# Cross attention and the choice of experts by halves of the tokens, with the expert rows of the first half between the units of the second

## The chip, the cores and the metric

The kernel runs on one core of one Trainium2 chip. The metric is the device time in microseconds. A core has TensorE (PE, with its weight loads as PEld), VectorE (DVE), ScalarE (ACT), GpSimd (POOL) and SyncE (SP, which here only issues DMAs), and 16 DMA engines.

## The reference, cut to what matters

512 tokens of width 1024 pass a state-space layer, a windowed attention and a hybrid layer (all untouched by the change), then a cross attention to 256 memory tokens and a layer of 16384 experts.

```
# cross attention, 4 heads of 256; h = rmsnorm(x), m = rmsnorm(mem)
q = h @ wq;  k, v = split(m @ wkv)
x = x + softmax(q k^T / 16) v @ wo
# experts: 8 heads, 16 experts a head, so 128 a token
q = rmsnorm(x) @ wq                          # 8 heads, 2 halves of 128
sc = einsum('thpd,hpnd->thpn', q, sub_keys)  # 128 scores a half
top_v, top_i = top_k(sc, 16)
best_v, pos = top_k(top_v[0] + top_v[1], 16) # of 256 sums a head
ids = 128 * top_i[0] + top_i[1] at pos;  gate = softmax(best_v)
wgt = gate * gelu(u_table[ids] . h)
x = x + sum(wgt * v_table[ids]);  out = rmsnorm(x)
```

Every token thus reads 128 rows of u and v, 8 KB together: 537 MB for 512 tokens.

## The kernel before, in words

Tokens lie on the 128 partitions in TT = 4 tiles. The stages run one behind the other: mamba, attention, hybrid, cross_attention (L2039), peer (L2230). Each stage is made of blocks; a block has one instruction stream for each engine, and all engines meet at its end.

**Weights.** A weight unit is 128x1024 numbers (512 KB). SyncE streams the units in order into a ring of four (stream_weights, L158). A product in full precision is made of three passes over a high and a low part. The parts of a unit are made either on GpSimd alone (split_weights, L179: L196 the high part, L199 the low) or the high part on ScalarE (high_weight, L208) and the low part on GpSimd (low_weights, L216; L220). There is room for the parts of two units, so high_weight(u) waits until unit u-2 has been used. TensorE takes a unit either by column (L243: 24 matmuls, moving operand as wide as the tokens) or in tokens_out (L252: 6 matmuls of 512 columns for each tile of tokens).

**Cross attention.** cross_in (L2053): norm of the tokens and of the memory (NormTurn, L286: squares, mean, root, a diagonal, turned on TensorE, high part on ScalarE, low on VectorE), then 8 units of q over 512 tokens, 8 of k over 256 memory tokens, 8 of v. cross_core (L2130): 8 steps (tile, pair of heads) of scores, maximum, exponential, scaling, turning, then the product with v. project_and_add (L853): 8 units of the output product for four tiles, added to the residual.

**Choice.** peer_in (L2354): norm, 16 units of queries for four tiles, the scores against the keys, and on VectorE the top 16 of each (best_16, L2333) for three tiles, two units at a time. Choice.vector (L2277) makes from them the 64 expert numbers of one part (a tile has two parts, PARTS = 8); part 0 is chosen in the middle of peer_in, the others, and the fourth tile's top 16, between the expert rows.

**Experts.** peer_experts (L2477): for each of the 4x128 slots GpSimd issues one indirect DMA (L2532) that brings, for the 128 tokens of a tile, the token's u and v row, 1 MB together, called a row here. ROWS = 16 rows have a buffer; GROUP = 4 rows are handled together: VectorE makes the dot products with u (L2547), ScalarE the gelu (L2579), VectorE the weights (L2552), ScalarE a diagonal matrix of each (L2586), TensorE adds diagonal times v to the tile's banks (L2609: a matmul stands in the trace as two instructions, so a row has four). TensorE's last use of a row (row_used) frees its buffer for the next indirect DMA. The streams are loops (Fori). LastNorm (L2615) closes each tile.

Of the kernel before, what the change touches and what calls it, by code (L numbers as in the profile page):

```python
# [26 lines left out]
P = 128  # L27
SEQ = 512
# [5 lines left out]
UNIT = 1024  # L34

# [53 lines left out]
class Machine:  # L89
# [45 lines left out]

    def steps(self, eng, sem):

        return Steps(eng, sem, self.steps_at.get(id(sem), 0))
# [19 lines left out]
def stream_weights(m, sp, n):  # L158


# [3 lines left out]
    total = w.shape[0]  # L164
# [6 lines left out]
    if n <= 0:  # L171
        return
    with sp.Fori(0, n // RING) as i:
        for s in range(RING):
            sp.wait_ge(m.w_split, i * RING + (u0 - RING + s + 1))
            sp.dma_start(m.ring[:, s, :], w[i * RING + (u0 + s)]).then_inc(m.w_loaded[s], 16)
# [38 lines left out]

def low_weights(m, pool, n):  # L216

    for u in range(m.split, m.split + n):
        pool.wait_ge(m.w_high, u + 1)
        pool.tensor_tensor(m.parts[:, u % 2, 1, :], m.ring[:, u % RING, :], m.parts[:, u % 2, 0, :], ALU.subtract)\  # L220
            .then_inc(m.w_split, 1)
    m.split += n
# [29 lines left out]
def tokens_out(m, pe, chunks, kt, lhs, tiles, done, before_bank, bank_of):  # L252


    for c in range(chunks):
        for kk in range(kt // 2):
# [15 lines left out]
            mm.then_inc(m.w_used, 1)  # L272

# [11 lines left out]

class NormTurn:  # L286

    def __init__(self, m, c, name, src, turned, gain, tiles, width, banks):
# [4 lines left out]
        self.squares = c.enter_context(nc.sbuf_tensor(name + "_squares", [P, tiles, width], F32))  # L296
# [11 lines left out]
    def vector(self, dve, step):  # L308
# [13 lines left out]
    def scalar_rstd(self, act):  # L322
# [3 lines left out]
    def tensor(self, pe):  # L326
        pe.wait_ge(self.diag_ready, self.tiles)
        for k in range(self.width // P):
# [5 lines left out]
            mm.then_inc(self.turned_in_bank, 1)  # L334

    def scalar_turned(self, act):
# [5 lines left out]
    def vector_turned(self, dve):  # L342
        for k in range(self.width // P):
            dve.wait_ge(self.high_ready, k + 1)
            dve.scalar_tensor_tensor(self.turned[1][:, k, :], self.banks[k % len(self.banks)][:, 0:self.tiles * P], self.gain(k),  # L345
                                     self.turned[0][:, k, :], ALU.mult, ALU.subtract).then_inc(self.turned_ready, 1)

# [1682 lines left out]
def copy_columns(m, act, n, u0, free, dst, banks, width):  # L2030

    act.sem_inc(free, RING)
    with act.Fori(0, n // RING) as i:
        for b in range(RING):
            act.wait_ge(m.w_used, i * RING + (u0 + b + 1))
            act.activation(dst[:, i * RING + b, :], banks[b][:, 0:width], ACT.Copy).then_inc(free, 1)


def cross_attention(m):  # L2039
    nc = m.nc  # L2040
    with ExitStack() as c:
        sb = lambda n, s, d=F32: c.enter_context(nc.sbuf_tensor(n, s, d))
        q_ch = sb("xa_q", [P, DT, SEQ])
        k_ch = sb("xa_k", [P, DT, MEM])
        v_tok = sb("xa_v", [P, MT, D])
        cross_in(m, q_ch, k_ch, v_tok)
        o_ch = [sb(f"xa_o_{x}", [P, DT, SEQ], F32R) for x in ("high", "low")]
        cross_core(m, q_ch, k_ch, v_tok, o_ch)
        with ExitStack() as c2:
            project_and_add(m, c2, "xa_out", None, o_ch, DT, None, None)  # L2050


def cross_in(m, q_ch, k_ch, v_tok):  # L2053
    nc, ins = m.nc, m.ins
    with ExitStack() as c:
# [4 lines left out]
        h = [sb(f"xa_h_{x}", [P, DT, SEQ], F32R) for x in ("high", "low")]  # L2060
# [714 lines left out]
```

## Time and profile before

| | us |
|---|---|
| median of 3 runs | 3060.78 (3060.56 to 3067.02) |
| profiled execution, span from first to last instruction | 3059.1 |
| PE / DVE / POOL / ACT busy | 2439.3 / 1600.6 / 1514.5 / 608.5 |
| from the first instruction of cross attention to the first gather | 1379.0 to 1750.3 |
| from the first gather to the end | 1750.3 to 3059.1 |

The page gives no other time of the profiled execution than its span; the median of the runs stands 1.7 us above it. In the timeline a line gives the start, the length, engine, line of the code, operation, output and inputs, how many instructions were merged, and in brackets the idle time before them with what ended it.

### The profile page before, as it was taken

To read this page: it belongs to the slowest core of one execution; us is meant where nothing else is said; L and a number is where in the kernel's file an instruction comes from. 1 tells how busy PE (TensorE), PEld (TensorE's weight loads), DVE (VectorE), ACT (ScalarE), POOL (GpSimd) and SP (SyncE) were. 2 spreads that over 40 slices of the span, in tenths; PEclk is the share of its full clock that TensorE was granted. 3 is DMA by queue.
4 is the path that set the end of the run, shared out by engine and by line. 5 is a ranking of instruction groups with operands and counts; after the bars stand their busy time and mean duration, and the time that the engine had idled before them with its cause. 6 is when DMAs were issued, how large, how long until landed. Compare 5 with 4: busy or idle time off the path is not lost. (4 is left out here: it accounts for less than half of the span.)

```text
span 3059.1 us, 30918 instructions
## 1 busy us (share of the span) xinstructions
PE 2439.3 (80%) x9336; PEld 1609.0 (53%) x9336; DVE 1600.6 (52%) x3273; ACT 608.5 (20%) x1482; POOL 1514.5 (50%) x1075
## 2 busy tenths in 40 slices
PE   7999678798879979667888668686877868786776
PEld 6887567687768839556767523232323333332332
DVE  1255792324431548642116875756666575757554
ACT  2111241114321220012312111111212121212111
POOL 5775545472257721244445445464555545454552
PEclk9999789898889979889999879898998989898999
DMA  3332002221113300012312199999999999999997
GB/s 121 97 96 76 1 7 62 62 90 35 31 60 96 96 1 1 7 55 69 110 56 84 59 422 422 422 422 421 412 422 422 422 409 422 421 422 411 422 421 304
DMA packets 103709, 641.76 MB, mean 210 GB/s; under 512 B 12609, under 2 KB 12993, under 8 KB 37953
## 3 DMA queue, kind: packets, MB, share of 16 engines
q0 software_dynamic: 73728, 536.90, 42.3%
q1 hardware_dynamic: 29888, 103.72, 10.7%
q8 instruction: 47, 0.77, 0.1%
q14 instruction: 46, 0.37, 0.0%
HBM read 638.48 MB, written 2.10 MB: 209 GB/s over the span
## 5 line engine op out<-in xcount | busy, mean ns | idle before, releaser
L2609 PE MATMUL bank<-peer_rows,peer_diag 128*128 128x512 f32 x2048 | 972.0, 634 | 320.3 <-ACT peer_diag L2586 320.2
L2609 PEld LDWEIGHTS bank<-peer_rows,peer_diag 128*128 128x128 f32 x2048 | 406.9, 203 | 886.1 <-issue 481.5
L2547 DVE CUSTOM_DVE_ANT_0 peer_rows<-peer_rows,peer_h_tok 128x1024 f32<-128x1024 f32 x512 | 620.3, 1224 | 442.7 <-DMA peer_rows<-in_peer_uv,peer_at 439.6
L2532 POOL DMA_INDIRECT peer_rows<-in_peer_uv,peer_at x512 | 606.2, 1184 | 281.7 <-issue 118.0
L196 POOL TENSOR_TENSOR w_parts<-ring,zero 128x1024 fp32r<-128x1024 f32 x164 | 314.7, 1919 | 487.6 <-PE bank L265 167.6
L199 POOL TENSOR_TENSOR w_parts<-ring,w_parts 128x1024 fp32r<-128x1024 f32 x164 | 400.6, 2443 | 29.3 <-POOL w_parts L196 29.3
L2579 ACT ACTIVATE peer_acts<-peer_dots 128x4 f32<-128x4 f32 x128 | 26.3, 206 | 932.9 <-DVE peer_dots L2547 932.9
L2522 POOL COPY peer_at<-peer_ids 128x4 uint32 x128 | 39.7, 310 | 336.4 <-PE bank L2609 335.5
L2586 ACT ACTIVATE peer_diag<-ident,peer_weight 128x128 f32<-128x128 f32 x512 | 163.9, 390 | 48.4 <-DVE peer_weight L2552 45.9
L247 PE MATMUL bank<-ssm_h_high,w_parts 128*128 128x512 f32 x512 | 158.0, 389 | 1.0 <-ACT ssm_z_gate L570 1.0
L247 PEld LDWEIGHTS bank<-ssm_h_high,w_parts 128*128 128x128 f32 x512 | 96.1, 188 | 21.2 <-issue 1.4
L450 DVE TENSOR_SCALAR ssm_acc<-bank,cols 128x512 f32<-128x512 f32 x32 | 25.9, 810 | 154.8 <-PE bank L247 154.8
L265 PE MATMUL bank<-w_parts,att_h_high 128*128 128x512 f32 x320 | 98.5, 389 | 1.6 <-DVE att_h_low L345 1.6
L247 PE MATMUL bank<-ssm_h_low,w_parts 128*128 128x512 f32 x256 | 99.6, 389 | 0.0
L247 PE MATMUL bank<-hyb_h_high,w_parts 128*128 128x512 f32 x320 | 98.8, 389 | 1.0 <-ACT hyb_gate L1338 1.0
L247 PE MATMUL bank<-peer_h_high,w_parts 128*128 128x512 f32 x256 | 82.0, 394 | 1.8 <-DVE peer_h_low L345 1.8
L265 PE MATMUL bank<-w_parts,ssm_y_high 128*128 128x512 f32 x256 | 80.8, 397 | 1.6 <-DVE ssm_y_low L345 1.6
L265 PE MATMUL bank<-w_parts,ssm_h_high 128*128 128x512 f32 x256 | 79.0, 390 | 1.6 <-DVE ssm_h_low L345 1.6
L452 DVE TENSOR_SCALAR hyb_acc<-bank,cols 128x512 f32<-128x512 f32 x20 | 15.0, 751 | 110.7 <-PE bank L247 110.7
L265 PEld LDWEIGHTS bank<-w_parts,att_h_high 128*128 128x128 f32 x320 | 60.0, 188 | 14.1 <-DVE att_h_low L345 1.8
L247 PEld LDWEIGHTS bank<-hyb_h_high,w_parts 128*128 128x128 f32 x320 | 60.1, 188 | 13.9 <-issue 1.4
L720 POOL TENSOR_TENSOR ssm_cut<-upto,ssm_a 128x512 f32<-128x512 f32 x32 | 40.6, 1271 | 46.2 <-PE bank L742 46.2
(570 smaller groups left out, 3864.2 us busy)
## 6 DMA issues: line engine op xcount, KB each, us to landing
ring<-in_weights SPq DMA_DIRECT2D x180, 512.0 KB, 3.5
peer_rows<-in_peer_uv,peer_at POOLq DMA_INDIRECT x512, 26.8
resid<-in_x SPq DMA_DIRECT2D x1, 2048.0 KB, 7.7
out<-resid SPq DMA_DIRECT2D x4, 512.0 KB, 7.8
xa_mem<-in_mem SPq DMA_DIRECT2D x1, 1024.0 KB, 5.1
peer_keys<-in_peer_keys SPq DMA_DIRECT2D x1, 1024.0 KB, 7.3
ssm_o_gain<-in_rows SPq DMA_DIRECT2D x1, 512.0 KB, 3.4
att_o_gain<-in_rows SPq DMA_DIRECT2D x1, 512.0 KB, 3.3
```

What stands on the lines that cost most here:

```text
L196: pool.tensor_tensor(high, m.ring[:, s, :], zeros, ALU.add).then_inc(m.w_high, 1)
L199: pool.tensor_tensor(low, m.ring[:, s, :], high, ALU.subtract).then_inc(m.w_split, 1)
L247: mm = pe.matmul(out, m.parts[:, s % 2, a, k * P:(k + 1) * P], rhs[b][:, k, :], start=(k == 0 and (a, b) == PASSES[0]), stop=(k == DT - 1 ...
L265: mm = pe.matmul(bank_of(c, t)[:, :], lhs[a][:, k, t * P:(t + 1) * P], m.parts[:, u % 2, b, (k % 2) * 512:(k % 2 + 1) * 512], start=(k == ...
L450: step(dve.tensor_scalar(half, bank[:, :], tap(3), shift, ALU.mult, ALU.add))
L720: pool.tensor_tensor(cut[:, i % 2, :, :], m.upto[:, :].rearrange("p (o l) -> p o l", o=1).broadcast_to([P, HPG, P]), a[:, ch, g * HPG:(g + ...
L2522: pool.tensor_copy(at[:, g, :], ids[:, t, bass.ds(i * ROWS + (begin + GROUP * g), GROUP)])\
L2532: pool.indirect_dma_start(rows[:, s, :], None, ins["peer_uv"], bass.IndirectOffsetOnAxis(ap=at[:, g, r:r + 1], axis=0))\
L2547: dot = dve.tensor_tensor_reduce(rows[:, s, 0:D], rows[:, s, 0:D], h_tok[:, t, :], 1.0, 0.0, ALU.mult, ALU.add, dots[:, g, r:r + 1])
L2579: act.activation(acts[:, g, :], dots[:, g, :], ACT.Gelu).then_inc(acts_ready, 1)
L2586: act.activation(diag[:, d, :], m.ident[:, :], ACT.Copy, scale=weight[:, g, r:r + 1])\
L2609: mm = pe.matmul(m.banks[2 * t + half][:, :], diag[:, s % (2 * GROUP), :], rows[:, s, D + half * 512:D + (half + 1) * 512], start=False, s ...
```

## The change

The tail of the kernel is cut in two halves of two tiles (PAIR = 256 tokens). In order: cross_memory (norm, k and v of the memory, once); cross(0) and peer_in(0) for the first half; then choose(1), cross(1), choose(2), choose(3), peer_in(1) for the second half, each with the object `experts` passed in as `x`; then finish. Units of wq, wo and of the query weights are streamed and split a second time for the second half (AGAIN = 32 units). In all these blocks the high parts are made on ScalarE and the low parts on GpSimd.

`experts` hands out its work in steps. Every engine's stream calls it at set places, and call h of each engine belongs together: GpSimd issues the fetch of a group (three groups ahead: AHEAD = 3, fetched at the end of peer_in(0)), VectorE makes the weights of group h-1 and the dots of group h, ScalarE the diagonals of group h-1 and the gelu of group h, TensorE the sums of group h-1. A group is now 2 rows, and 8 rows have a buffer. The steps are 12 in cross_q, 9 in the core, 8 in the output product, 21 in peer_in(1) and 8 in each of the three choose: 74 of 256 before finish. The part chosen within peer_in(0), part 0, comes behind its fourth pair; parts 4 to 7 are chosen in finish. The four tiles' sums share banks 6 and 7. The streams of the tail have no loops except SyncE's.

```diff
+AGAIN = 32
+PAIR_T = 2
+PAIR = PAIR_T * P
...
+def tail(m):
...
+        cross_memory(m, k_ch, v_tok)
+        cross(m, 0, k_ch, v_tok, NONE)
+        experts = Experts(m, c, h_tok, choice)
+        peer_in(m, 0, h_tok, choice, NONE, experts)
+        choose(m, choice, 1, experts)
+        cross(m, 1, k_ch, v_tok, experts)
+        choose(m, choice, 2, experts)
+        choose(m, choice, 3, experts)
+        peer_in(m, 1, h_tok, choice, experts, None)
+        finish(m, choice, experts)
...
+        @block.gpsimd
+        def _(pool):
+            low_weight(m, pool, u0)
+            low_weight(m, pool, u0 + 1)
+            x.gpsimd(pool, NORM_STEPS)
+            for k in range(DT):
+                if k + 2 < DT:
+                    low_weight(m, pool, u0 + k + 2)
+                x.gpsimd(pool)
+        @block.tensor
+        def _(pe):
+            norm.tensor(pe, x)
+            pe.wait_ge(norm.turned_ready, DT)
+            for k in range(DT):
+                pe.wait_ge(m.w_split, u0 + k + 1)
+                if k >= 4:
+                    pe.wait_ge(q_copied, k - 3)
+                column(m, pe, u0 + k, h, bank(k)).then_inc(m.w_used, 1)
+                x.tensor(pe)
+        @block.vector
+        def _(dve):
+            step = m.steps(dve, m.dve_step)
+            norm.vector(dve, step, x)
+            norm.vector_turned(dve, step, x)
+            x.vector(dve, step, DT)
+            m.keep(step)
+        @block.scalar
+        def _(act):
+            norm.scalar_sums(act)
+            high_weight(m, act, u0)
+            high_weight(m, act, u0 + 1)
+            norm.scalar_rstd(act, x)
+            norm.scalar_turned(act, x)
+            for k in range(DT):
+                if k + 2 < DT:
+                    high_weight(m, act, u0 + k + 2)
+                act.wait_ge(m.w_used, u0 + k + 1)
+                act.activation(q_ch[:, k, :], bank(k), ACT.Copy).then_inc(q_copied, 1)
+                x.scalar(act)
...
+                x.tensor(pe)
+            pe.wait_ge(turn_copied, N)
...
+                if j % 2:
+                    mm.then_inc(out_done, 1)
+                    x.tensor(pe)
...
                mul.then_inc(p_ready, 1)
+                x.vector(dve, step)
+            x.vector(dve, step)
...
+ROWS = 8
+GROUP = 2
...
+PER_PART = PART * TOPK
+CHOICE_STEPS = 8
...
        for r in range(n):
            last = dve.max(out_v(r)[:, eight], of(r))
        step(last)
+        x.vector(dve, step)
...
+    def scalar(self, act, k, x):
         t, at = self.slots(k)
+        x.scalar(act, 4)
...
+            low_weight(m, pool, u0)
+            low_weight(m, pool, u0 + 1)
+            x.gpsimd(pool, NORM_STEPS)
+            for k in range(HP + 1):
+                if k + 2 < HP:
+                    low_weight(m, pool, u0 + k + 2)
+                x.gpsimd(pool)
+            if begin:
+                begin.gpsimd(pool, AHEAD)
...
+            for k in range(HP + 1):
+                if k < HP:
+                    pe.wait_ge(m.w_split, u0 + k + 1)
+                    if k >= 2:
+                        pe.wait_ge(q_copied, k - 1)
+                    column(m, pe, u0 + k, h, q_bank(k)).then_inc(m.w_used, 1)
+                if k >= 1:
+                    j = k - 1
+                    pe.wait_ge(q_copied, j + 1)
+                    if j >= 4:
+                        pe.wait_ge(scores_copied, j - 3)
+                    for t in range(PAIR_T):
+                        mm = pe.matmul(sc_bank(j)[:, t * KEYS:(t + 1) * KEYS], q[:, j % RING, t * P:(t + 1) * P],
+                                       keys[:, j, :], start=True, stop=True)
+                    mm.then_inc(scores_done, 1)
+                x.tensor(pe)
...
+                if begin and k == HP // 2 + 3:
+                    choice.scalar(act, 0, NONE)
...
+            def pair(p):
+                s = (2 * p) % RING
+                dve.wait_ge(scores_copied, 2 * p + 2)
+                best_16(dve, step, 2 * PAIR_T, lambda r: sc[:, s + r // PAIR_T, r % PAIR_T, :],
+                        lambda r: sc2[:, r // PAIR_T, r % PAIR_T, :], lambda r: top[:, r // PAIR_T, r % PAIR_T, :],
+                        lambda r: top_i[:, r // PAIR_T, r % PAIR_T, :])
...
+            for k in range(HP + 1):
+                if k >= 2 and k % 2 == 0:
+                    pair(k // 2 - 1)
+                x.vector(dve, step)
+                if begin and k == HP // 2:
+                    dve.wait_ge(choice.count_made, 1)
+                    choice.vector(dve, step, 0, scratch, NONE)
...
+GROUPS_ALL = TT * SLOTS // GROUP
+GROUPS_TILE = SLOTS // GROUP
+GROUPS_PART = PER_PART // GROUP
+AHEAD = 3
+STEPS_ALL = GROUPS_ALL + 2
...
+    def gpsimd(self, pool, n=1):
+        for _ in range(n):
+            g = self.fetched
+            self.fetched += 1
+            if g >= GROUPS_ALL:
+                continue
+            t, first = divmod(g * GROUP, SLOTS)
+            if first % PER_PART == 0:
+                pool.wait_ge(self.choice.ids_ready, 2 * t + first // PER_PART + 1)
+            for r in range(GROUP):
+                j = g * GROUP + r
+                if j >= ROWS:
+                    pool.wait_ge(self.row_used, j - ROWS + 1)
+                pool.indirect_dma_start(self.rows[:, j % ROWS, :], None, self.m.ins["peer_uv"],
+                                        bass.IndirectOffsetOnAxis(ap=self.choice.ids[:, t, first + r:first + r + 1], axis=0))\
+                    .then_inc(self.loaded[j % ROWS], 16)
...
+    def vector(self, dve, step, n=1):
+        for _ in range(n):
+            h = self.dve_at
+            self.dve_at += 1
+            if h >= GROUPS_TILE + 1 and h % GROUPS_TILE == 1:
+                self.vector_sum(dve, step, h // GROUPS_TILE - 1)
+            if h >= GROUPS_TILE + 2 and h % GROUPS_TILE == 2:
+                self.vector_last(dve, h // GROUPS_TILE - 1)
+            if 1 <= h <= GROUPS_ALL:
+                g = h - 1
+                t, first = divmod(g * GROUP, SLOTS)
+                dve.wait_ge(self.acts_ready, g + 1)
+                dve.tensor_tensor(self.weight[:, g % 4, :], self.acts[:, g % 4, :],
+                                  self.choice.gates[:, t, first:first + GROUP], ALU.mult).then_inc(self.weight_ready, 1)
+            if h < GROUPS_ALL:
+                for r in range(GROUP):
+                    j = h * GROUP + r
+                    s = j % ROWS
+                    dve.wait_ge(self.loaded[s], 16 * (j // ROWS + 1))
+                    dot = dve.tensor_tensor_reduce(self.rows[:, s, 0:D], self.rows[:, s, 0:D], self.h_tok[:, j // SLOTS, :],
+                                                   1.0, 0.0, ALU.mult, ALU.add, self.dots[:, h % 4, r:r + 1])
+                dot.then_inc(self.dots_ready, 1)
...
+    def scalar(self, act, n=1):
+        for _ in range(n):
+            h = self.act_at
+            self.act_at += 1
+            if 1 <= h <= GROUPS_ALL:
+                g = h - 1
+                act.wait_ge(self.weight_ready, g + 1)
+                for r in range(GROUP):
+                    j = g * GROUP + r
+                    if j >= 2 * GROUP:
+                        act.wait_ge(self.row_used, j - 2 * GROUP + 1)
+                    act.activation(self.diag[:, j % (2 * GROUP), :], self.m.ident[:, :], ACT.Copy,
+                                   scale=self.weight[:, g % 4, r:r + 1]).then_inc(self.diag_ready, 1)
+            if h < GROUPS_ALL:
+                act.wait_ge(self.dots_ready, h + 1)
+                act.activation(self.acts[:, h % 4, :], self.dots[:, h % 4, :], ACT.Gelu).then_inc(self.acts_ready, 1)
...
+    def tensor(self, pe, n=1):
+        for _ in range(n):
+            h = self.pe_at
+            self.pe_at += 1
+            if not 1 <= h <= GROUPS_ALL:
+                continue
+            for r in range(GROUP):
+                j = (h - 1) * GROUP + r
+                slot = j % SLOTS
+                pe.wait_ge(self.diag_ready, j + 1)
+                if slot == 0 and j > 0:
+                    pe.wait_ge(self.sum_taken, j // SLOTS)
+                for half in range(2):
+                    mm = pe.matmul(self.m.banks[6 + half][:, :], self.diag[:, j % (2 * GROUP), :],
+                                   self.rows[:, j % ROWS, D + half * 512:D + (half + 1) * 512],
+                                   start=(slot == 0), stop=(slot == SLOTS - 1), skip_group_check=True)
+                mm.then_inc(self.row_used, 1)
...
+def finish(m, choice, experts):
+    nc = m.nc
+    turns = []
+    h, part = experts.dve_at, TT + 0
+    while h <= STEPS_ALL:
+        if part < PARTS and h >= GROUPS_PART * (part - 1) - CHOICE_STEPS - AHEAD - 8:
+            turns.append(part)
+            part, h = part + 1, h + CHOICE_STEPS
+        else:
+            turns.append(None)
+            h += 1
+    with ExitStack() as c:
+        scratch = c.enter_context(nc.sbuf_tensor("peer_scratch_last", [P, 3, PART * TOPK * TOPK], F32))
...
```

## Rows read from the trace of the kernel before

**Rows 1.** Page, part 2: GB/s moved in forty slices of the span
```profile
GB/s 121 97 96 76 1 7 62 62 90 35 31 60 96 96 1 1 7 55 69 110 56 84 59 422 422 422 422 421 412 422 422 422 409 422 421 422 411 422 421 304
```

**Rows 2.** Waits from 1752 us on: waiter, releaser, us, times, longest
```profile
DVE peer_rows L2547 <- DMA peer_rows<-in_peer_uv,peer_at: 439.6, 381, 7.9
```

**Rows 3.** Timeline: start of cross attention, first gather, first and last dot
```profile
1378.99 1.23 DVE L311 CUSTOM_DVE_ANT_0 xa_norm_squares<-resid 128x1024 f32<-128x1024 f32 x1 [1.19 <-PEq L129]
...
1750.35 1.16 POOL L2532 DMA_INDIRECT peer_rows<-in_peer_uv,peer_at  x1 [0.98 <-POOL peer_at L2522]
...
1756.09 1.23 DVE L2547 CUSTOM_DVE_ANT_0 peer_rows<-peer_rows,peer_h_tok 128x1024 f32<-128x1024 f32 x1 [7.86 <-DMA peer_rows<-in_peer_uv,peer_at]
...
3040.67 1.23 DVE L2547 CUSTOM_DVE_ANT_0 peer_rows<-peer_rows,peer_h_tok 128x1024 f32<-128x1024 f32 x1 [1.25 <-DMA peer_rows<-in_peer_uv,peer_at]
```

**Rows 4.** Page, part 6: the memory tokens' DMA, KB each, us to landing
```profile
xa_mem<-in_mem SPq DMA_DIRECT2D x1, 1024.0 KB, 5.1
```

**Rows 5.** Timeline: the four-tile norm ahead of the queries
```profile
1604.95 1.23 DVE L311 CUSTOM_DVE_ANT_0 peer_norm_squares<-resid 128x1024 f32<-128x1024 f32 x1 [1.69 <-PEq L129]
...
1606.11 2.91 DVE L311 CUSTOM_DVE_ANT_0 peer_norm_squares<-resid 128x1024 f32<-128x1024 f32 x1
...
1626.74 0.49 PE L247 MATMUL bank<-peer_h_high,w_parts 128*128 128x512 f32 x1 [1.83 <-DVE peer_h_low L345]
```

**Rows 6.** Timeline of ScalarE: high parts and copies of k's columns
```profile
1459.46 1.06 ACT L213 ACTIVATE w_parts<-ring 128x1024 fp32r<-128x1024 f32 x1 [6.92 <-PE bank L247]
1460.43 0.36 ACT L2118 ACTIVATE xa_k<-bank 128x256 f32<-128x256 f32 x1
1462.34 1.06 ACT L213 ACTIVATE w_parts<-ring 128x1024 fp32r<-128x1024 f32 x1 [1.55 <-PE bank L247]
...
1466.37 1.06 ACT L213 ACTIVATE w_parts<-ring 128x1024 fp32r<-128x1024 f32 x1 [2.71 <-PE bank L247]
```

**Rows 7.** Timeline: high parts at the v units; one low part
```profile
1493.63 1.06 ACT L213 ACTIVATE w_parts<-ring 128x1024 fp32r<-128x1024 f32 x1 [2.77 <-PE bank L265]
1496.53 1.06 ACT L213 ACTIVATE w_parts<-ring 128x1024 fp32r<-128x1024 f32 x1 [1.84 <-PE bank L265]
1500.37 1.06 ACT L213 ACTIVATE w_parts<-ring 128x1024 fp32r<-128x1024 f32 x1 [1.80 <-PE bank L265]
...
1460.60 2.42 POOL L220 TENSOR_TENSOR w_parts<-ring,w_parts 128x1024 fp32r<-128x1024 f32 x1 [4.16 <-ACT w_parts L213]
```

**Rows 8.** Timeline: one step of the attention core, and its products
```profile
1512.85 0.69 DVE L2186 TENSOR_REDUCE xa_stat<-bank 128x2 f32<-128x512 f32 x1 [105.85 <-PE bank L2159]
1515.03 0.62 DVE L2191 TENSOR_SCALAR xa_p<-xa_p,xa_stat 128x256 f32<-128x256 f32 x2
...
1516.20 1.89 PE L2159 MATMUL bank<-xa_k,xa_q 128*128 128x256 f32 x8
1535.98 14.00 PE L2176 MATMUL bank<-xa_pt,xa_v 128*128 128x512 f32 x32 [0.69 <-ACT xa_pt L2214]
```

**Rows 9.** Timeline of VectorE: the choice of part 0, one top-k pair
```profile
1689.35 2.79 DVE L2288 TENSOR_TENSOR peer_scratch<-peer_top_v 128x1024 f32<-128x1024 f32 x1 [0.21 <-DVE peer_top_f L2466]
...
1711.62 1.26 DVE L2342 MAX8 peer_top<-peer_sc 128x8 f32<-128x128 f32 x6
...
1720.52 1.26 DVE L2342 MAX8 peer_top<-peer_sc 128x8 f32<-128x128 f32 x6 [0.23 <-ACT peer_sc L2433]
```

**Rows 10.** Timeline: one group of four rows, weight to sums
```profile
2209.38 0.16 DVE L2552 TENSOR_TENSOR peer_weight<-peer_acts,peer_gates 128x4 f32<-128x4 f32 x1 [0.27 <-ACT peer_acts L2579]
2209.66 1.28 ACT L2586 ACTIVATE peer_diag<-ident,peer_weight 128x128 f32<-128x128 f32 x4 [0.31 <-DVE peer_weight L2552]
2210.11 7.13 PE L2609 MATMUL bank<-peer_rows,peer_diag 128*128 128x512 f32 x16 [1.94 <-ACT peer_diag L2586]
```

**Rows 11.** Windows of queries and experts: PE, PEld, DVE, ACT, POOL, clock, DMA
```profile
1627.00:1735.00 108.00, 102.15 (x512) 86.47 (x511) 78.56 (x394) 21.66 (x50) 61.68 (x28) 0.99 0.15 49
2000.00:2400.00 400.00, 309.04 (x652) 129.39 (x650) 254.91 (x560) 72.15 (x211) 207.71 (x203) 0.91 1.01 420
```

More of the change, by code:

```diff
@@ L170, in stream_weights @@
         u0, n = RING, n - RING
[L171 to L176, printed above, removed]
+    while n > 0:
+        back = 0 if u0 < total - AGAIN else AGAIN
+        some = n if back else min(n, total - AGAIN - u0)
+        with sp.Fori(0, some // RING) as i:
+            for s in range(RING):
+                sp.wait_ge(m.w_split, i * RING + (u0 - RING + s + 1))
+                sp.dma_start(m.ring[:, s, :], w[i * RING + (u0 - back + s)]).then_inc(m.w_loaded[s], 16)
+        u0, n = u0 + some, n - some
 def split_weights(m, pool, n):
@@ L2027, with cross_memory @@
 MT = MEM // P
[L2030 to L2039, printed above, removed]
+def tail(m):
     nc = m.nc
     with ExitStack() as c:
[L2042 to L2053, printed above, removed]
+        h_tok = c.enter_context(nc.sbuf_tensor("peer_h_tok", [P, TT, D], F32))
+        choice = Choice(m, c)
+        k_ch = c.enter_context(nc.sbuf_tensor("xa_k", [P, DT, MEM], F32))
+        v_tok = c.enter_context(nc.sbuf_tensor("xa_v", [P, MT, D], F32))
+        cross_memory(m, k_ch, v_tok)
[8 more added lines that the diff above has]
+        finish(m, choice, experts)
+MT = MEM // P
+def cross_memory(m, k_ch, v_tok):
     nc, ins = m.nc, m.ins
@@ L2330, in scalar, with best_16 @@
            .then_inc(self.soft_out, 1)
[L2333 removed]
+        x.scalar(act, CHOICE_STEPS - 4)
+def best_16(dve, step, n, values, left, out_v, out_i, x=NONE):
     for pick in range(2):
@@ L2343, in best_16 @@
         step(last)
-        if hold is not None:
-            dve.sem_inc(hold, 1)
+        x.vector(dve, step)
         for r in range(n):
@@ L2351, in best_16, with choose, _, peer_in @@
         step(last)
-def peer_in(m, h_tok, choice):
+        x.vector(dve, step)
+def choose(m, choice, k, x):
+    nc = m.nc
+    with ExitStack() as c:
+        scratch = c.enter_context(nc.sbuf_tensor(f"peer_scratch{k}", [P, 3, PART * TOPK * TOPK], F32))
+        block = c.enter_context(nc.Block(no_gpsimd_drain=True))
+        @block.vector
+        def _(dve):
+            step = m.steps(dve, m.dve_step)
+            choice.vector(dve, step, k, scratch, x)
+            m.keep(step)
+        @block.scalar
+        def _(act):
+            choice.scalar(act, k, x)
+        @block.tensor
+        def _(pe):
+            x.tensor(pe, CHOICE_STEPS)
+        @block.gpsimd
+        def _(pool):
+            x.gpsimd(pool, CHOICE_STEPS)
+def peer_in(m, half, h_tok, choice, x, begin):
     nc, ins = m.nc, m.ins
+    t0 = PAIR_T * half
     with ExitStack() as c:
-        sb = lambda n, s, d=F32: c.enter_context(nc.sbuf_tensor(n, s, d))
-        sem = lambda n: m.sem(c, n)
-        h = [sb(f"peer_h_{x}", [P, DT, SEQ], F32R) for x in ("high", "low")]
+        sb = lambda n, s, d=F32: c.enter_context(nc.sbuf_tensor(f"{n}{half}", s, d))
+        sem = lambda n: m.sem(c, f"{n}{half}")
+        h = [sb(f"peer_h_{y}", [P, DT, PAIR], F32R) for y in ("high", "low")]
         m.open_parts(c)
@@ L2444, in _ @@
             step = m.steps(dve, m.dve_step)
-            norm.vector(dve, step)
-            norm.vector_turned(dve)
+            def pair(p):
[4 more added lines that the diff above has]
+                        lambda r: top_i[:, r // PAIR_T, r % PAIR_T, :])
+                dve.sem_inc(sc_free, 2)
+                for j in range(2):
+                    dve.tensor_copy(choice.top_v[:, :, 2 * p + j, :], top[:, j, :, :])
+                    last = dve.tensor_copy(choice.top_f[:, :, 2 * p + j, :], top_i[:, j, :, :])
+                step(last)
@@ L2502, in peer_experts @@
-        scratch = [m.ring[:, s, 0:PART * TOPK * TOPK] for s in range(3)]
-        last_norm = LastNorm(m, c, m.ring[:, 3, :], h_tok, row_used)
+        self.m, self.h_tok, self.choice = m, h_tok, choice
+        self.rows = sb("peer_rows", [P, ROWS, 2 * D])
+        self.dots = sb("peer_dots", [P, 4, GROUP])
+        self.acts = sb("peer_acts", [P, 4, GROUP])
+        self.weight = sb("peer_weight", [P, 4, GROUP])
+        self.diag = sb("peer_diag", [P, 2 * GROUP, P])
+        self.gain = sb("last_gain", [P, D])
```

589 lines of the change are left out of this document (272 added, 317 removed).

## The prediction

> **What bounds the kernel now.** I read first the row of bytes moved over the slices of the span. The reader sees two kernels: twenty-three slices in which the DMA engines move 1 to 121 GB/s, and then sixteen at 409 to 422 and a last one of 304 [rows 1]. In the second part VectorE waits 439.6 us for expert rows, 381 times [rows 2]: the gathers end last there, and no faster engine would help. The first dot starts at 1756.09 and the last, 511 rows later, at 3040.67 [rows 3]: 2.514 us for a row. So the end is the start of the gathers, plus 512 rows, plus a tail of 18.4 us (3059.1 less 3040.7). The change can win only by starting the gathers sooner than 1750.3, and loses all the time in which, once begun, they don't run at full rate.
>
> **Part A, up to the first step of the experts.** Cross attention starts at 1379.0 [rows 3].
>
> Memory: its DMA lands after 5.1 us [rows 4], then the norm. The four-tile norm took 21.8 us from first square to first column [rows 5]; with two tiles and shorter turns I take 12.5 (bounds 10 and 15). At the norm's start there is a contention: one square takes 1.23 us and the next, beside GpSimd's parts, 2.91 [rows 5]; I leave it inside the 12.5. The Trainium skill, page "SBUF — State Buffer", section "Who interferes with whom", says that a VectorE instruction with two inputs in SBUF and a GpSimd one that reads SBUF exclude each other for a whole instruction; the trace agrees (1.23 and 2.91). By it each dot that meets a low part in the new blocks would wait up to one low part, which speaks against the change; the slack below swallows it, so that the sum stays the same.
> A column unit of 256 is pinned by the parts: high parts start at 1459.46, 1462.34, 1466.37 [rows 6], so a unit takes TensorE 2.88 and two units take 6.91. Eight: 3 x 6.91 + 2 x 2.88 = 26.5. Two-tile token units go by 6.74 a pair, 2.9 on TensorE [rows 7], so eight take 26. Memory: 5 + 12.5 + 26.5 + 27 with the last copies, plus 2 for the first parts = 73.
>
> cross(0): norm 12.5, q 27, core 23 (first scores 2; the eight steps lie between 1512.85 and 1535.98, so four are 11.6; the products took 14.0 for 512 columns [rows 8], half of it 7; last copies 2.5), output 3.7 for the first parts and 26 + 1, changes of block 2.3 = 95.5.
>
> peer_in(0): norm 12.5; a unit is 2.88 and some 0.5 for the scores (four instructions of half the columns of those in rows 8), 3.4. VectorE comes to the choice after nine units and its fourth pair: 30.6 + 6.3; the choice took 22.3 (1689.35 to 1711.6), and a pair of six rows 8.90 [rows 9], of which some 1.2 a row and 1.5 fixed, so 6.3 for four rows. Four pairs follow: 12.5 + 30.6 + 6.3 + 22.3 + 25.2 + 2 = 99. A ends at 1379 + 73 + 95.5 + 99 = 1646.5, bounds 1630 and 1670. The gathers' start moves forward by some 103 us. That is all that can be won.
>
> **Part B, the second half with 74 steps between.** Full rate would be 148 rows x 2.514 = 372 us. What a step costs is the point. The order in each stream chains it: ScalarE can make the diagonals of a step only after the unit's high part and copy, which wait for TensorE to end that unit's columns; TensorE adds the group only after that, and starts the next unit after that. Four rows took TensorE 7.13 us, and it began 0.45 after ScalarE's first diagonal [rows 10]: two rows 3.42 (8 x 0.43).
> - q unit: high part 0.97 and copy 0.36 [rows 6], 0.1, diagonal 0.45, rows 3.42, columns 2.88: 8.2. Eight less the last high parts: 64. The norm with four steps inside: 26 (rows 4 x 3.42, roots, turning). cross_q 91 with its change of block.
> - core step: scores 1.89, maximum to scaled 2.8 (1512.85 to 1515.65) [rows 8], then only VectorE's weight, diagonal 0.5, rows 3.42, waits 0.4: 9.0. Four, and a last of 5.2; the products 14.00 for 32 instructions of 512, at half width 1.8 a step, with copy, diagonal and rows 6.4, four times: 25.6. Core 69.
> - output unit: 0.1 + 0.97 + 0.45 + 3.42 + 2.8 = 7.7; eight, with 3.7 ahead and the additions: 66.
> - peer_in(1): an odd unit is q's with the scores' copy, 8.55. At an even one VectorE first waits for that copy, runs the pair (6.3), and only then makes the weights for which the diagonals wait: 1.8 + 0.25 + 6.3 + 0.2 + 0.45 + 3.42 + 2.88 = 15.3. Seven even 107, eight odd 68, first and last 20, norm 26, end 3: 224.
> - choose: VectorE's 18 (22.3 less some 4 for operations stretched beside GpSimd, as the first: 2.79 [rows 9] where such a one else takes 1.23), 8 x 3.0 for weights and dots: 42, with block 43; three: 129.
> B = 91 + 69 + 66 + 224 + 129 = 579, or 7.8 a step, 207 over full rate. GpSimd's two issues a group (1.16 each [rows 3]) and the low part (2.42 [rows 7]) come to some 5 us and fit in 8.2; a fetch waits behind a low part, a low part behind a fetch that waits for TensorE's last use of a buffer, and neither is late within 8.2. The 32 units streamed again, 0.52 MB each at 422 GB/s, are 40 us of DMA time; in B the queues have 200 us to spare, so nothing, but 40 if B ran at full rate. Eight more blocks end in a meeting of all engines, 1.2 to 1.7 us of idle time each at those before [rows 3, 5], which the sums above hold at about 1. Loops become straight code, for which the trace shows no price; I take nothing, up to 10 us. Tile 0's sums are taken out of banks 6 and 7 before TensorE may begin tile 1: two additions, some 2 us, hidden by the buffers in C and not in B.
>
> The low end of B is 412 (372 + 40); TensorE's own work is 377 (74 x 3.42, and 124 for columns, core and norms). The high end, with every low part on the chain (32 x 2.42 = 77) and TensorE at the experts' clock (9% of 377, 34), is 690. I stand near my chain, since it is read from the program's order.
>
> Clock: the queries ran at a granted clock of 0.99, so nearly always at 2.4 GHz, the experts at 0.91, in part at 1.2 [rows 11]. B mixes columns, rows and pauses, say 0.95: 5% of 377 us, half of it hidden: 10.
>
> **Part C, finish.** The dots of 182 groups are left, of which three are on their way. Nine us until the next row lands, 357 rows x 2.514 = 897, a tail of 15 (18.4 less two rows of TensorE): 921. Eight buffers are enough if a buffer's own latency is below 8 x 2.514 = 20.1: issue to first dot was 5.8 [rows 3], its neighbour 2.5, dot, gelu, weight, diagonal, sum 4.3: 12.6. Bounds 900 (rows at full rate from the first us on, a shorter tail) and 945. Parts 4 to 7 cost VectorE 18 each, between steps where it uses 3.0 of 5.0: hidden; were they not, 20 us.
>
> Sum: 1646.5 + 579 + 10 + 921 = 3156.5; with 1.7 for what the median has over the span, 3158 us, slower by 97 (3.2%). Said otherwise: won 103 at the start, lost 207 to the chained steps.
>
> **Rivals.**
> Overlap holds: the engines' queues let the chains slide over one another and a step costs what its busiest resource does. For it: VectorE, ScalarE and GpSimd are under 5 us a step. Against: the copy and the diagonals of a unit stand behind the wait for that same unit in one stream. B = 412, C as above: 1646.5 + 412 + 921 + 1.7 = 2981. The change wins when the mean step is under (3059 - 1646 - 921)/74 = 6.65 us.
> Half of it: steps of some 6.7, as when the pairs hide and the clock stays full while A is also short by 15: about 3060.
> Finish starves: eight buffers don't keep the queue full, for a latency under load that this trace, with sixteen and 422 GB/s, can't show. Half a microsecond a group is 91 us: 3250.
>
> **How the numbers follow.** Forecast 0.72; its own range is 3085 to 3225: A 20 either way, C 20, and B 50 less where a copy or a pair overlaps more than the order says, 60 more where low parts reach the chain; not all at once, overlap 0.12, half 0.08, starving 0.08. Under 0.2% (6 us) can't be told from none. Faster: 0.12 + 0.03; same 0.03; slower 0.72 + 0.02 + 0.08 = 0.82. The range 3040 to 3225 leaves out overlap, starving and the edges, 0.2.
>
> **What would show it.** First expert dot near 1648 and, in B, 200 to 300 GB/s where full rate is 422; TensorE waiting for the diagonals some 2 us at an odd unit and 8 at an even one; about 15 us from an even unit of peer_in(1) to the next; 422 GB/s in finish. I am wrong if B takes under 490 us, if the first dot stands after 1700, or if finish falls under 410 GB/s.

## The result, and the profile after

After: 3176.66 us median of 4 runs (3172.97 to 3181.36); before, on the same chip: 3062.28 (3060.56 to 3067.02). The ratio is 1.0373 (95% interval 1.0355 to 1.0390): 114 us slower. Forecast were 3158 us, 97 slower, with a range of 3085 to 3225. The profiled execution has a span of 3172.8 us.

The page's first part and its forty slices of GB/s and granted clock, kernel after:

```profile
span 3172.8 us, 29686 instructions
...
PEclk9999889898899889799979899988999999999999
...
GB/s 123 93 99 61 1 21 72 56 98 1 60 74 94 45 1 8 27 106 93 127 192 369 240 297 361 391 209 166 318 421 422 421 420 422 411 421 422 422 421 322
```

Against [rows 1] the reader sees three stretches instead of two. The gathers begin two slices sooner; then come eight slices, the new blocks, at 166 to 391 GB/s, none of them full; then finish, at 411 to 422 as the experts had before. Where the first and last dot stand, one line's own view (shortest, median and longest duration in ns, then the first and last start):

```profile
L2733 DVE CUSTOM_DVE_ANT_0 peer_rows<-peer_rows,peer_h_tok x512: 1210/1225/3382, 1647.1 to 3158.1; 128x1024 f32<-128x1024 f32 x171
```

The dots begin at 1647.1 instead of 1756.1 and end at 3158.1 instead of 3040.7 [rows 3]: 109 won, 226 lost between. The stages of that loss, by windows (length, then busy time and instructions of PE, PEld, DVE, ACT and POOL, granted clock, DMA share, GB/s). They are choose(1), cross_q(1), the core, the output product, choose(2) with choose(3), peer_in(1), and finish. From the fourth window on the limits lie 2 to 7 us behind the blocks' own ends, which are 1861, 1926, 2011 and 2249.5:

```profile
1647.00:1685.70 38.70, 27.03 (x56) 10.87 (x56) 34.46 (x83) 9.31 (x25) 16.79 (x15) 0.87 0.83 327
1685.70:1780.00 94.30, 74.08 (x317) 46.74 (x318) 46.76 (x74) 27.03 (x65) 47.09 (x31) 0.93 0.87 330
1780.00:1863.00 83.00, 58.83 (x157) 30.35 (x155) 33.02 (x73) 28.65 (x61) 20.64 (x21) 0.90 0.67 242
1863.00:1933.00 70.00, 56.03 (x164) 32.15 (x165) 37.95 (x59) 13.10 (x33) 38.51 (x24) 0.95 0.87 315
1933.00:2018.00 85.00, 65.75 (x128) 25.81 (x128) 74.75 (x171) 25.71 (x61) 43.78 (x34) 0.90 0.97 393
2018.00:2244.00 226.00, 146.00 (x639) 94.36 (x638) 104.30 (x404) 46.29 (x116) 75.90 (x55) 0.85 0.61 222
2244.00:3173.00 929.00, 694.78 (x1472) 271.75 (x1470) 556.04 (x1128) 182.43 (x569) 373.18 (x360) 0.98 0.99 409
```

No engine is busy for the whole of any of them; peer_in(1) is the worst, 226 us with TensorE busy for 146 and the DMA at 222 GB/s. So the time is in waits. The waits from 1647 to 2247 (waiter, releaser, us, times, longest):

```profile
POOL peer_rows L2710 <- PE bank L2792: 259.1, 108, 13.1
...
PE bank L2792 <- ACT peer_diag L2769: 183.0, 59, 24.7
...
ACT w_parts L221 <- PE bank L260: 127.3, 20, 8.0
ACT peer_diag L2769 <- DVE peer_weight L2726: 122.1, 47, 12.1
DVE peer_top L2487 <- ACT peer_sc L2618: 107.4, 8, 15.2
```

Read it from the top as one circle. The gathers wait for TensorE to free a row; TensorE waits for the diagonals; ScalarE, which makes them, waits for TensorE to use up a weight unit, and for the weights; VectorE, which makes those, waits for the scores.

The timeline of one q unit (kernel after) shows the first half of that circle:

```profile
1733.37 1.06 ACT L221 ACTIVATE w_parts<-ring 128x1024 fp32r<-128x1024 f32 x1 [6.33 <-PE bank L260]
1734.33 0.37 ACT L2232 ACTIVATE xa_q<-bank 128x256 f32<-128x256 f32 x1
1734.51 2.34 POOL L227 TENSOR_TENSOR w_parts<-ring,w_parts 128x1024 fp32r<-128x1024 f32 x1 [2.74 <-ACT w_parts L221]
1734.60 0.68 ACT L2769 ACTIVATE peer_diag<-ident,peer_weight 128x128 f32<-128x128 f32 x2
...
1735.04 5.40 PE L2792 MATMUL bank<-peer_rows,peer_diag 128*128 128x512 f32 x8 [1.77 <-ACT peer_diag L2769]
...
1735.40 1.46 DVE L2726 TENSOR_TENSOR peer_weight<-peer_acts,peer_gates 128x2 f32<-128x2 f32 x1 [4.56 <-ACT peer_acts L2773]
```

ScalarE idles 6.33 us until TensorE has ended the unit's columns, makes the high part and the copy, and only then the diagonals. TensorE idles 1.77 us in the meantime, and its next columns wait behind the rows. The weights for these diagonals had been made one step before.

The second half, at an even unit of the queries in peer_in(1):

```profile
2085.01 0.87 DVE L2487 MAX8 peer_top<-peer_sc 128x8 f32<-128x128 f32 x4 [14.07 <-ACT peer_sc L2618]
...
2090.80 0.16 DVE L2726 TENSOR_TENSOR peer_weight<-peer_acts,peer_gates 128x2 f32<-128x2 f32 x1
...
2091.00 0.69 ACT L2769 ACTIVATE peer_diag<-ident,peer_weight 128x128 f32<-128x128 f32 x2 [6.02 <-DVE peer_weight L2726]
2091.45 6.51 PE L2792 MATMUL bank<-peer_rows,peer_diag 128*128 128x512 f32 x8 [7.73 <-ACT peer_diag L2769]
```

VectorE sat idle for 14.07 us for these scores, with the operands of a 0.16 us multiplication ready. It ran the pair first (5.8 us), ScalarE waited 6.02 for the weight, and TensorE 7.73.

### The profile page after: what moved, and what is told of

Its sections match the earlier page's. It is cut to its first block and busy times, and to the rows that moved or that the text cites. A ratio compares the mean times of both kernels' runs of the same rounds, so it can differ in the third digit from the quotient of the medians.

```text
span 3172.8 us, 29686 instructions
## 1 busy us (share of the span) xinstructions
PE 2474.3 (78%) x9928; PEld 1635.1 (52%) x9928; DVE 1634.0 (51%) x3449; ACT 712.9 (22%) x1717; POOL 1429.0 (45%) x946
## 5 line engine op out<-in xcount | busy, mean ns | idle before, releaser
L2792 PE MATMUL bank<-peer_rows,peer_diag 128*128 128x512 f32 x2048 | 1000.0, 635 | 408.4 <-ACT peer_diag L2769 407.5
L2710 POOL DMA_INDIRECT peer_rows<-in_peer_uv,peer_ids x512 | 544.0, 1063 | 832.1 <-PE bank L2792 779.8
L204 POOL TENSOR_TENSOR w_parts<-ring,zero 128x1024 fp32r<-128x1024 f32 x132 | 253.0, 1917 | 353.0 <-PE bank L297 154.6
L207 POOL TENSOR_TENSOR w_parts<-ring,w_parts 128x1024 fp32r<-128x1024 f32 x132 | 321.5, 2436 | 23.6 <-POOL w_parts L204 23.6
L227 POOL TENSOR_TENSOR w_parts<-ring,w_parts 128x1024 fp32r<-128x1024 f32 x80 | 196.0, 2454 | 201.7 <-ACT w_parts L221 201.7
L2773 ACT ACTIVATE peer_acts<-peer_dots 128x2 f32<-128x2 f32 x256 | 51.8, 202 | 699.4 <-DVE peer_dots L2733 699.4
L221 ACT ACTIVATE w_parts<-ring 128x1024 fp32r<-128x1024 f32 x80 | 83.8, 1056 | 254.9 <-PE bank L260 183.3
L2726 DVE TENSOR_TENSOR peer_weight<-peer_acts,peer_gates 128x2 f32<-128x2 f32 x256 | 59.7, 233 | 107.7 <-ACT peer_acts L2773 99.1
L260 PE MATMUL bank<-peer_h_high,w_parts 128*128 128x256 f32 x512 | 106.1, 300 | 3.7 <-POOL w_parts L227 2.6
L2487 DVE MAX8 peer_top<-peer_sc 128x8 f32<-128x128 f32 x128 | 27.9, 280 | 120.8 <-ACT peer_sc L2618 120.1
L260 PEld LDWEIGHTS bank<-peer_h_high,w_parts 128*128 128x128 f32 x512 | 82.8, 194 | 9.3 <-issue 4.3
```

What stands on the lines that cost most here:

```text
L204: pool.tensor_tensor(high, m.ring[:, s, :], zeros, ALU.add).then_inc(m.w_high, 1)
L207: pool.tensor_tensor(low, m.ring[:, s, :], high, ALU.subtract).then_inc(m.w_split, 1)
L221: act.activation(m.parts[:, u % 2, 0, :], m.ring[:, u % RING, :], ACT.Copy).then_inc(m.w_high, 1)
L260: mm = pe.matmul(out, m.parts[:, s % 2, a, k * P:(k + 1) * P], rhs[b][:, k, :], start=(k == 0 and (a, b) == PASSES[0]), stop=(k == DT - 1 ...
L2710: pool.indirect_dma_start(self.rows[:, j % ROWS, :], None, self.m.ins["peer_uv"], bass.IndirectOffsetOnAxis(ap=self.choice.ids[:, t, first ...
L2726: dve.tensor_tensor(self.weight[:, g % 4, :], self.acts[:, g % 4, :], self.choice.gates[:, t, first:first + GROUP], ALU.mult).then_inc(sel ...
```

## The experiments

The theory: the loss comes from where the expert step stands in each engine's stream, behind the unit's own work, so that each step of 74 chains all engines. The rivals: the DMA traffic or the eight buffers limit it; or the mixed work costs what it costs, in any order. All ratios are to the kernel before on the same chip. The dots' first start, the queries' last columns and the last dot are from each profiled execution; they bound what lies between. Between the kernels they also shift with the stages ahead, which no experiment changes: the first columns of peer_in(0) stand at 1561.0 in after and, in the order of the table without e6, at 1571.1, 1558.5, 1566.4, 1563.1, 1569.9 and 1562.2. With that taken off, the last dot of e1 comes 56 us sooner than after's, and the medians say 55.

| kernel | median us (range) | ratio (95%) | first dot | last columns | last dot |
|---|---|---|---|---|---|
| after | 3176.7 (3173.0 to 3181.4) | 1.0373 (1.0355 to 1.0390) | 1647.1 | 2231.0 | 3158.1 |
| e1, weights before the pair | 3121.6 (3117.3 to 3128.7) | 1.0189 (1.0160 to 1.0218) | 1657.2 | 2190.6 | 3112.3 |
| e2, diagonals first in cross | 3148.0 (3144.8 to 3153.0) | 1.0286 (1.0256 to 1.0315) | 1644.5 | 2201.0 | 3128.4 |
| e3, both, and in the queries | 3074.3 (3061.6 to 3083.6) | 1.0026 (1.0006 to 1.0046) | 1652.5 | 2137.7 | 3059.5 |
| e4, no interleaving | 3178.9 (3175.5 to 3181.2) | 1.0382 (1.0352 to 1.0411) | 1882.1 | 1872.0 | 3160.9 |
| e5, e3 and the core | 3043.8 (3037.4 to 3054.0) | 0.9933 (0.9912 to 0.9955) | 1656.0 | 2113.0 | 3035.1 |
| e6, before with 8 rows | 3164.5 (3160.4 to 3170.0) | 1.0333 (1.0309 to 1.0357) | 1755.0 | | 3144.3 |
| e7, e5 and earlier steps | 3037.7 (3036.3 to 3044.0) | 0.9919 (0.9901 to 0.9937) | 1624.8 | 2122.4 | 3020.9 |

The kernel before had 3062.3 beside e1 to e4 and 3062.7 beside e5 to e7. The kernels e1, e2, e3 and e5 gather the same rows and stream the same units as after, with the same eight buffers and the same work on each engine; only the order differs. So what they win back was owed neither to the traffic nor to the buffers nor to the amount of work.

**e1.** VectorE's expert step is called ahead of the top-k pair.

```diff
             for k in range(HP + 1):
+                x.vector(dve, step)
                 if k >= 2 and k % 2 == 0:
                     pair(k // 2 - 1)
-                x.vector(dve, step)
```

> In the second half's query block VectorE does its expert step (weights of group h-1, dots of group h) before the top-k pair of an even unit, not behind it. Theory of the chained steps: the eight even steps fall from some 15.3 to 8.55 us, since ScalarE's diagonals no longer wait for the pair, so about 54 us less: 3123 us. Rival, TensorE's clock or the DMA queue sets the pace of the block: the order on VectorE is indifferent, 3170 to 3180 us.

55 us come back, from moving one call by one line. Three steps in a row of the queries in e1, TensorE's rows:

```profile
2092.82 3.70 PE L2792 MATMUL bank<-peer_rows,peer_diag 128*128 128x512 f32 x8 [1.60 <-ACT peer_diag L2769]
...
2101.43 3.70 PE L2792 MATMUL bank<-peer_rows,peer_diag 128*128 128x512 f32 x8 [1.59 <-ACT peer_diag L2769]
...
2110.03 3.70 PE L2792 MATMUL bank<-peer_rows,peer_diag 128*128 128x512 f32 x8 [1.59 <-ACT peer_diag L2769]
```

8.61 us from one to the next, even or odd. In after an even and an odd step take 25.7 together (six of them from 2051.67 to 2208.63, less 3 for tile 0's sum), in e1 17.2: 8.5 less. Seven or eight times that is 60 to 68, and from rows near the start of the block (2043.06 in after, 2058.38 in e1) to the first rows of finish (2250.18, 2203.71) e1 takes 62 us less. Of this 55 reach the median. It is the pair's length and the slow rows behind it, and shows the second half of the circle.

**e2.** ScalarE's expert step is called first in the loops of q and of the output product (the copy and the high part come behind it).

```diff
             for k in range(DT):
+                x.scalar(act)
                 if k + 2 < DT:
                     high_weight(m, act, u0 + k + 2)
                 act.wait_ge(m.w_used, u0 + k + 1)
                 act.activation(q_ch[:, k, :], bank(k), ACT.Copy).then_inc(q_copied, 1)
-                x.scalar(act)
```

> In the second half's q block and output block ScalarE does its expert step (diagonals, gelu) before the high part and the copy of a unit, so that TensorE finds the diagonals ready when the unit's columns end. The chained steps: 16 steps lose the wait of some 1.8 us each, and TensorE's rows of a step fall from 5.4 toward 3.4 us because it no longer pauses ahead of them: 28 us less by the wait alone (3149 us), up to 55 less with the clock (3122 us). Rival, the pace is set by the low parts on GpSimd or by the gathers: no change, 3170 to 3180 us.

29 us come back, at sixteen steps. TensorE's rows in the q loop of e2:

```profile
1729.62 3.59 PE L2792 MATMUL bank<-peer_rows,peer_diag 128*128 128x512 f32 x8
...
1735.92 3.59 PE L2792 MATMUL bank<-peer_rows,peer_diag 128*128 128x512 f32 x8
...
1742.23 3.59 PE L2792 MATMUL bank<-peer_rows,peer_diag 128*128 128x512 f32 x8
```

6.30 us a step instead of 8.33 or 10.03, no idle time ahead of the rows, and none of them slow. TensorE's own work is now what a q step costs: 3.42 for rows and 2.88 for columns. The 55 us that were thought possible with the clock did not come, since of the sixteen groups only two had been slow in after.

**e3.** e1 and e2 together, and ScalarE's step first in the queries too.

> Both changes of order together, and ScalarE's expert step first in the query block too. The chained steps: a unit of q costs TensorE's own 6.3 us, of output 6.3, of queries 6.9, so 54 + 28 + 28 = 110 us less than with the change: 3067 us. Rival, resources set the pace: 3170 to 3180 us. Between them, if another chain (VectorE's pair of 6.3 us beside two steps' dots) takes over: 3090 to 3110 us.

102 us come back, more than in e1 and e2 together (84), since the queries' units now lose ScalarE's chain as well: 18 us, where 28 was expected. The kernel stands 0.26% above before, hardly to be told from it. An even step in the queries of e3:

```profile
2118.21 0.87 DVE L2487 MAX8 peer_top<-peer_sc 128x8 f32<-128x128 f32 x4 [1.76 <-ACT peer_sc L2619]
...
2124.00 0.16 DVE L2726 TENSOR_TENSOR peer_weight<-peer_acts,peer_gates 128x2 f32<-128x2 f32 x1
2124.20 0.69 ACT L2769 ACTIVATE peer_diag<-ident,peer_weight 128x128 f32<-128x128 f32 x2 [6.02 <-DVE peer_weight L2726]
2124.65 0.30 PEld L2792 LDWEIGHTS bank<-peer_rows,peer_diag 128*128 128x128 f32 x2 [1.37 <-ACT peer_diag L2769]
```

ScalarE still waits 6.02 for a weight behind a pair, but TensorE only 1.2 to 1.4: its rows stand at 2109.70, 2116.55 and 2124.65, 6.85 and 8.10 apart. The step across a pair, 8.10 where 6.9 was expected, is what is missing.

**e4.** The second half's blocks get no expert steps; all rows are summed in finish.

```diff
-        choose(m, choice, 1, experts)
-        cross(m, 1, k_ch, v_tok, experts)
+        choose(m, choice, 1, NONE)
+        cross(m, 1, k_ch, v_tok, NONE)
```

(and so for choose 2, choose 3 and peer_in(1))

> The same two halves, with the weights streamed twice, but no expert step before the last block: the gathers (but for the first six rows) begin once the second half's queries are done. The chained steps: 1646 for the first half, then 56 + 95 + 75 for choices, cross attention and queries at their own pace, then 256 groups at 5.03 and a tail of 15: about 3160 us, so the interleaving as it stands is worth nothing. Rival, the interleaving gains and the price is the doubled weight units: this kernel then loses what was overlapped, some 100 us or more over the change: 3280 us.

The same as after within both intervals; the 3280 is out. The terms of the expectation add up to 3175, not to the 3160 that it gives, and 3179 was measured. Its first dot stands at 1882.1, so the second half's blocks alone take 235 us. With 148 rows at 2.514 us, 372, one behind the other they make 607; after, which mixes them, takes 602 (1647.1 to the last block's end at 2249.5). So the mixing, as it is ordered, hides next to nothing.

**e5.** e3, and in the attention core the expert step stands between the scores and the turning on TensorE, and first in each turn on VectorE and ScalarE.

```diff
                     mm.then_inc(scores_done, 1)
+                x.tensor(pe)
                 if i >= 1:
...
-                x.tensor(pe)
```

> Both changes of order, and the attention core too: TensorE adds the expert rows between the scores and the turning, VectorE and ScalarE do the expert step before the maximum and the exponential, and ahead of the products' copies. The chained steps: a core step falls from 10.5 us to some 6.7 (VectorE's weights, dots, maximum, scaling), a product step from 7.3 to 5.3: 23 us less than with both changes of order alone (3074): 3051 us, a little under the kernel before (3062). Rival, by now the gathers or TensorE's work set the pace: 3070 to 3078 us.

It beats before, by 0.67% (0.45 to 0.88). TensorE's rows at the steps of the scores in e5:

```profile
1778.45 3.60 PE L2792 MATMUL bank<-peer_rows,peer_diag 128*128 128x512 f32 x8
...
1783.61 3.60 PE L2792 MATMUL bank<-peer_rows,peer_diag 128*128 128x512 f32 x8
...
1789.21 3.60 PE L2792 MATMUL bank<-peer_rows,peer_diag 128*128 128x512 f32 x8
```

5.2 to 5.8 us a step, where after has 10.53; the products' steps take 5.16 instead of 7.34. Now ScalarE's change between gelu and exponential comes into the chain: a table load of 1.28 us stands at 1785.15, and the exponential starts behind it at 1786.44, 0.74 after VectorE had made its input. In after, the same loads ended while ScalarE waited for VectorE.

**e6.** The kernel before with ROWS = 8 and GROUP = 2, nothing else.

> The kernel before with 8 buffers and groups of 2 instead of 16 and 4. The theory that 8 buffers keep the queue full only while VectorE never leaves the rows for long: its seven choices of 18 us and four late top-16 of 9 us now empty the queue for some 12 and 4 us each: about 100 us more, 3160 us, with dips in the bytes moved at each choice and full rate between. Rival one, eight buffers are enough throughout: 3062 us. Rival two, eight are never enough: under 410 GB/s in every slice, 3250 us or more.

102 us slower, though eight buffers were enough in finish. The page's GB/s of e6:

```profile
GB/s 117 97 96 67 1 21 67 58 96 8 60 68 93 53 1 8 14 73 121 46 87 40 276 414 379 389 422 321 422 347 412 325 422 353 416 421 331 422 422 339
```

Between the dips it runs at 422 as well, with groups of two, so the smaller group is not the cause. In windows of 10 us seven deep dips are left, to 1 to 107 GB/s, as many as there are choices, and each starts 15 to 20 us behind the start of one. Each costs 14 to 18 us of gathers, where 12 were expected, and the late top-16 cost 2 at most, where 4 were. The seven dips add up to 108 us and so account for the 102. VectorE leaves the rows to choose a part, here the first time (VectorE's timeline of e6):

```profile
1774.35 0.08 DVE L2547 DVE_READ_ACCUMULATOR2_ANT peer_dots<- 128x1 f32 x1
...
1774.88 1.22 DVE L2288 TENSOR_TENSOR ring<-peer_top_v 128x1024 f32<-128x1024 f32 x1
...
1793.59 1.23 DVE L2547 CUSTOM_DVE_ANT_0 peer_rows<-peer_rows,peer_h_tok 128x1024 f32<-128x1024 f32 x1 [0.26 <-DVE peer_gates L2316]
```

From 1774.4 to 1793.6 no dot runs. Eight rows last 8 x 2.514 = 20.1 us less what a gather takes on its way; sixteen last 40.2 and cover the gap: before stays at 409 to 422 through its seven. In after, finish cuts each choice into eight pieces with a step between, and there is only one slice at 411 before the last. So the smaller ring came free together with the cut choice, and cost 102 us without it.

**e7.** e5, and expert steps begin at unit 12 of peer_in(0), five units sooner.

```diff
+        at = lambda k: begin if begin and k >= EARLY else x
...
+                if begin and k == EARLY:
+                    begin.gpsimd(pool, AHEAD)
...
+EARLY = 12
```

> The order of all blocks changed as in the kernel with the core too, and expert steps from unit 12 on in the first half's query block, while VectorE finishes its pairs: five steps run there in which the DMA engines stood idle (25 us of rows) for 13 us more of VectorE. The chained steps: 12 us less than that kernel, 3039 us. Rival, VectorE's longer list delays the block by as much as the rows gain: no change, 3050 us.

The lowest median: 0.81% below before (0.63 to 0.99). The first dot stands 31.2 us sooner than in e5 and the last 14.2, but 7.7 of both lie in the stages ahead. The rest of it: from the last columns to the last dot e7 takes 898.5 instead of 922.1, since five steps' rows have left finish, and from the first columns of peer_in(0) to the last columns 560.2 instead of 543.1, since the mixed units cost 17 of that again. That leaves 6.5, half of the 12 expected. Between the medians of e5 and e7 lie 6 us, and their intervals overlap, so that this step alone is not clear of noise.

## Why the prediction was right

**Part A.** The first dot was forecast near 1648 and stands at 1647.1; peer_in(0) begins at 1547.4, forecast 1547.5. Part of that is luck: over the five kernels in which nothing of this part is changed (after, e1, e2, e3, e5) the first dot lies between 1644.5 and 1657.2, and the first columns of peer_in(0), 86 us earlier, vary with it (1558.5 to 1571.1), since the stages ahead vary.

**Part B**, by its blocks, forecast and measured:

| block | forecast | measured |
|---|---|---|
| choose(1) | 43 | 39 |
| cross_q(1) | 91 | 94 |
| core(1) | 69 | 81 |
| output product(1) | 66 | 65 |
| choose(2), choose(3) | 86 | 85 |
| peer_in(1) | 224 | 239 |
| clock, all blocks | 10 | in the above |
| sum | 589 | 602 |

The chain was right: diagonals behind the unit's high part and copy, weights behind the pair. e1, e2 and e3 show it, each at its own place. The terms written down for the core add up to 67, not to the 69 that entered the sum. A q step was forecast at 8.2 and takes 8.33, or 10.03 behind slow rows; an odd query step 8.55 and takes 8.61 in e1; an even one 15.3 and takes 14.75 up to its rows (2051.67 to 2066.42). The waits that were named came too: TensorE waits 1.59 us for the diagonals at an odd unit and 7.73 at an even one, where 2 and 8 were forecast, and the windows of the new blocks above have 284 GB/s on the mean, where 200 to 300 was.

**The step that was mis-sized is the clock.** I took 5% of TensorE's work, half of it hidden: 10 us. TensorE's rows in the core and at the even units of the queries, after pauses of 2.96 to 10.7 us, take 5.38 to 6.72 instead of 3.70, in all twelve groups; in the q loop, after 1.77 us, two groups of six do. Over those fourteen groups the excess over 3.70 adds up to 29 us, all on the chain. Two of the core's steps, kernel after:

```profile
1799.26 5.40 PE L2792 MATMUL bank<-peer_rows,peer_diag 128*128 128x512 f32 x8 [2.96 <-ACT peer_diag L2769]
...
1809.79 5.40 PE L2792 MATMUL bank<-peer_rows,peer_diag 128*128 128x512 f32 x8 [2.96 <-ACT peer_diag L2769]
```

10.53 apart, where 9.0 was forecast. The granted clock over the first of these groups is 0.68, and over a group of 3.70 (1726.71 to 1730.40) 1.00. The granted clock of peer_in(1) is 0.85 in the windows above, of finish 0.98. So a long wait costs its length and then the slower rows behind it.

**A second, smaller term:** a step of the products takes 7.34 (1841.80 to 1849.14), not 6.4: I left out VectorE's low part of the products, 0.69, ahead of the weight in its stream. Four steps: 4 us. The sum taken out of the banks inside peer_in(1) put some 3 us on one step (17.73 from 2127.91 to 2145.64, where its like take 14.75), as foreseen. Clock (29 less 10), products and sum make 26 more than forecast; B came out only 13 above, since the three choose and the output product ended 6 sooner and the other steps of peer_in(1) about as much. That these errors cancel is luck; the 13 us are no measure of how well the steps were known.

**Part C.** 921 forecast, 923 measured (2249.5 to 3172.8), at 422 GB/s. "Finish starves" is wrong; e6 shows under which condition eight buffers do starve: where VectorE leaves the rows for a whole choice.

**The rivals.** "Overlap holds" (2981) is not what the change does. Its order keeps it from most of that: of the 196 us between after and 2981, e5 wins 133 with the same work. What holds the other 63 is not shown. The terms given for "Half of it" add up to 3050, not 3060; e3 and e5, at 6.77 and 6.39 us a step, lie to both sides of its 6.7. The point from which it decides was put at 6.65 us a step. From first dot to the end less C's 921, e3 has (3074.2 - 1652.5 - 921)/74 = 6.77 us and stands 0.26% above before; e5 has 6.39 and stands 0.67% below.

## What to carry to other kernels

When a second job is dealt out between the units of a first one, each engine runs its stream in order, so the place of the call within the unit decides whether the jobs overlap: put first what another engine waits for and whose inputs are ready (diagonals, small weights), and the long work behind it. Before judging such a change, run it with no interleaving: where the two take the same time, the mixing gains nothing, and the order within the unit is the first thing to change. Here that was worth 133 us of 3177. A shorter ring of buffers is paid for by every stretch in which its consumer does something else, so cut that work when cutting the ring.

## What was not expected of the hardware

**Pauses slow the rows behind them, but not each pause.** In after's mixed blocks the rows (a group of eight instructions) behind pauses of 1.5 to 1.6 us took 3.70 each time. Behind 1.77 in the q loop four groups took 3.70 and two 5.40; behind 1.92 at the products all took 3.70; behind 2.50, in a choice, one took 5.40; behind 2.89, once 3.70 and once 5.33; behind 2.96 and more, all were slow. Where the pause is gone (e2, e3) a group takes 3.59. At 3.70 TensorE ran at 2.4 GHz (granted clock 1.00, 1726.71 to 1730.40); at 5.40, a part of the eight instructions ran at 1.2 (0.68, 1735.04 to 1740.44). So the length of the pause alone did not decide it, and what else does stays open.

**A tiny VectorE instruction waits out a long one of GpSimd's.** The multiplication of 128x2 numbers took 1.46 us in the q unit above and ended at 1736.86, where the low part beside it (from 1734.51, 2.34 long) ended at 1736.85. Thirteen of the 256 such multiplications, all in the mixed blocks, took 1.46 to 1.75; the median is 0.16, and in e4, where none meets a low part, the longest is 0.164. The longest of the 512 dots took 3.38 us; in e4, where no low part runs beside a dot, the longest is 1.23:

```profile
L2733 DVE CUSTOM_DVE_ANT_0 peer_rows<-peer_rows,peer_h_tok x512: 1216/1225/1227, 1882.1 to 3160.9; 128x1024 f32<-128x1024 f32 x171
```

The Trainium skill, page "SBUF — State Buffer", section "Who interferes with whom", says that VectorE and GpSimd share a pair of ports as an exclusive lock, and that a VectorE instruction with two inputs in SBUF contends with a GpSimd instruction that reads SBUF. Both rows agree. It did not decide the time: a stretched weight is that of the next group, whose diagonals came one step later, and with a mean of 1.236 us against a median of 1.225 all 512 dots together lost some 6 us.
